# The last five down matrices of the second mixture stage: loaded whole instead of by column halves

## The chip, the cores and the metric

The kernel runs on one core of one Trainium2 chip. The metric is the device time of one execution in microseconds (us); a program of one core is as long as that core. TensorE is called PE here, its weight loads PEld, VectorE DVE, ScalarE ACT, GpSimd POOL, and SyncE, whose queue issues nearly all weight transfers, SP.

## The reference, cut to what matters

The program is a small backbone of two layers (a bidirectional state-space mixer, then differential attention), each followed by a grouped top-2 mixture of 16 experts. Everything is float32. The change lies at the very end, in the mixture of the second layer, which runs over 256 latent tokens:

```
def grouped_moe(h, router_w, router_b, w_gate, w_up, w_down):
    ...
    combine = jnp.sum(jax.nn.one_hot(idx, N_EXPERTS, dtype=F32) * wsel[..., None], axis=1).astype(h.dtype)
    out = jnp.zeros_like(hf)
    for e in range(N_EXPERTS):
        u = jax.nn.silu(hf @ w_gate[e]) * (hf @ w_up[e])
        out = out + combine[:, e:e + 1] * (u @ w_down[e])
    return out.reshape(shp)
...
        xl = xl + g2 * grouped_moe(hl2, router_w, router_b, moe_w_gate[i], moe_w_up[i], moe_w_down[i])
```

Each expert has a gate and an up matrix of 1024 x 512 and a down matrix of 512 x 1024. Each of the three is 2,097,152 bytes.

## The kernel before

The second mixture stage (`moe1`, an object of class `Moe`) sorts the 16 experts by the number of their tokens and calls them by rank, 0 to 15. The ranks are put into seven groups, 0 to 6. The three ranks 9, 10 and 11 form group 5 and the two ranks 12 and 13 form group 6; each rank has 32 columns of PE there. PE, DVE, ACT and SP each run a program of their own, written out in order, and meet at semaphores.

For a group `n` PE makes the gate product and the up product (`product`, the matmuls of L1776), transposes the activated result (`u_transpose`, L1785), makes the down product, and adds the rows into the output (`combine`, the matmuls of L1915, one each for two token tiles and two column halves; DVE adds them into `X` in L1925). DVE multiplies each half of the down product by the layer's gate before it is combined (`gated_half`, L2100).

The down product makes 1024 columns, in two halves of 512 (`NB`), since one bank of PSUM holds 512. For groups 5 and 6 each half is a call of its own, `down_half(pe, n, half)` (L1818), and `tensor_end` puts the calls in this order:

```
                self.down_half(pe, n - 1, 0)
                self.u_transpose(pe, n, n % 2)
                self.combine(pe, n - 1, (0, 1))
                self.down_half(pe, n - 1, 1)
                self.down_half(pe, n, 0)
                self.combine(pe, n - 1, (2, 3))
                self.combine(pe, n, (0, 1))
                self.down_half(pe, n, 1)
                self.combine(pe, n, (2, 3))
```

Here `n` is 6, the last group. These calls are the last that PE does; behind them DVE adds the last pieces, and SP stores the output (L2841).

All 48 matrices of the stage pass through nine slots of 16 KB per partition (six in `ring`, one in `arena`, one that is `hT`, and one split in three). `seq` is the order of the loads, and `after` names for each load the use that frees its slot. SP goes through `seq`, waits for that use (`used`) and issues the load. A whole matrix lies in DRAM so that each partition's 16 KB are in one piece.

The five last loads, the down matrices of groups 5 and 6, are called `tail` and are treated apart. `sync_rest` leaves them out of its loop and issues them behind it, group by group. For a group it waits first for the slots of all its matrices, then issues the left halves of all of them, then the right halves (L1748). A half is 1 MB, in pieces of 2 KB. `half_full` gives the semaphore and the value at which all matrices of the group have landed by that half, and `down_half` waits for this one value.

Of the kernel before, what the change touches and what calls it, by code (L numbers as in the profile page):

```python
# [23 lines left out]
D = 1024  # L24
# [3 lines left out]
NB = 512  # L28
# [68 lines left out]
def backbone(nc, x, c, ctx, c_ctx, ada_w, ada_b, norm1_g, norm2_g,  # L97
# [4 lines left out]
    with es:  # L102
# [3 lines left out]
        def sem(name):  # L106
            return es.enter_context(nc.semaphore(name))
# [28 lines left out]
        def slot(s, a):  # L136
            flat = ring[:, s, :] if s < SLOTS else (arena[:, 4096:8192], hT[:, :, :].rearrange("p k t -> p (k t)"))[s - SLOTS]
            return flat.rearrange("p (a b) -> p a b", a=a)
# [9 lines left out]
        full = [sem(f"slot{s}_full") for s in range(SLOTS + 3)]  # L148
        SPLIT = SLOTS + 2

        def split_pieces():

            flat = X[:, :, :].rearrange("p t n -> p (t n)")
            return flat[:, 0:2 * D], arena[:, 0:D], arena[:, 9216:9216 + D]

        def load(eng, s, src, a):
            if s != SPLIT:
                eng.dma_start(slot(s, a), src).then_inc(full[s], 16)
                return
            c, w_ = a // 4, SLOT // a  # L160
            for dst, k0, k1 in zip(split_pieces(), (0, 2 * c, 3 * c), (2 * c, 3 * c, 4 * c)):
                eng.dma_start(dst.rearrange("p (k n) -> p k n", n=w_), src[:, k0:k1, :]).then_inc(full[s], 16)

        def weight(s, a, k, part):

            if s != SPLIT:
                return slot(s, a)[:, k, part]
            x_, a0, a1 = split_pieces()
            at, w_ = k * (SLOT // a), SLOT // a
            base, off = (x_, at) if at < 2 * D else (a0, at - 2 * D) if at < 3 * D else (a1, at - 3 * D)  # L170
            return base[:, off:off + w_][:, part]

        def half_pieces(s, half):

            part = slice(half * NB, (half + 1) * NB)
            if s != SPLIT:
                return [(0, 4, slot(s, 4)[:, :, part])]
            return [(k0, k1, v.rearrange("p (k n) -> p k n", n=D)[:, :, part]) for v, k0, k1 in zip(split_pieces(), (0, 2, 3), (2, 3, 4))]

        def wait_full(pe, s, fill):  # L180

            n = 48 if s == SPLIT else 16
            pe.wait_ge(full[s], fill * n + n)
# [1056 lines left out]
        def carver(base, at):  # L1240

            def take(*shape):
                nonlocal at
                v = carve(base, at, *shape)
                at += int(np.prod(shape))
                assert at <= base.shape[1], at
                return v
            return take
# [11 lines left out]
        class Moe:  # L1260

            def __init__(self, tag, layer, tiles, order, ahead, slots, fills, before, norm_before, norm_bufs):
# [14 lines left out]
                G = self.ng = len(order)  # L1277
# [47 lines left out]
                for i, u_ in enumerate(self.seq):  # L1325
                    if i < len(slots):
                        s_ = slots[i]
                    else:
                        f = next(freed)
                        while self.place[f][0] >= SLOTS and closed[u_][0] > keep:  # L1330
                            f = next(freed)
# [3 lines left out]
                    loads[s_] += 1  # L1335
                self.last_slots = sorted(range(SLOTS), key=lambda s_: closed[self.holder[s_]][0])
                self.end_fills = loads
                self.tail = [(2, r) for g in (G - 2, G - 1) for r, _, _ in self.groups[g]] if self.masked else []
                self.copies = P // sum(w_ for _, _, w_ in self.groups[G - 1])
                assert len({self.place[u_][0] for u_ in self.tail}) == len(self.tail) and self.seq[len(self.seq) - len(self.tail):] == self.tail  # L1340
                assert not self.masked or (self.copies in (2, 4) and all(w_ == UNIT for g in self.groups[G - 2:] for _, _, w_ in g))
                halves = [sum(n % 2 == j for n in range(self.first, G)) for j in range(2)]
                kept = [0, 0] if self.masked else [G // 2, (G - 1) // 2]
# [26 lines left out]
                k = carver(arena, 16384)  # L1370
# [357 lines left out]
            def sync_rest(self, sp):  # L1728
                expert = {r: r for r in range(NPRE)}
                for m, r in self.seq[len(self.slots):]:  # L1730
                    if len(expert) == NPRE:
                        sp.wait_ge(*self.routed("PERM"))
                    if r not in expert:
                        expert[r] = sp.value_load(self.perm[0:1, r:r + 1], min_val=0, max_val=NE - 1)
                    if (m, r) in self.tail:
                        continue
                    src, a = self.weights(expert[r], m)
                    sp.wait_ge(*self.used(*self.after[(m, r)]))
                    load(sp, self.place[(m, r)][0], src, a)
                for i in range(2 if self.tail else 0):  # L1740
                    units = self.tail_units(i)
                    for u_ in units:
                        sp.wait_ge(*self.used(*self.after[u_]))
                    for half in range(2):
                        for m, r in units:
                            src, a = self.weights(expert[r], m)
                            for k0, k1, dst in half_pieces(self.place[(m, r)][0], half):
                                sp.dma_start(dst, src[:, k0:k1, half * NB:(half + 1) * NB]).then_inc(full[self.half_full(i, half)[0]], 16)  # L1748

            def tail_units(self, i):  # L1750

                first = len(self.groups[self.ng - 2])
                return self.tail[first:] if i else self.tail[:first]

            def half_full(self, i, half):

                s_, f = self.place[self.tail[2 * i + half]]
                pieces = sum(len(half_pieces(self.place[u_][0], half)) for u_ in self.tail_units(i))
                return s_, f * (48 if s_ == SPLIT else 16) + 16 * pieces

            def product(self, pe, n, m, dst, lhsT, part=slice(0, NB)):

# [38 lines left out]
            def down_half(self, pe, n, half):  # L1801

                s, at, i, lhsT = self.s, self.at, n - (self.ng - 2), uT[:, n % 2]
                if half == 0:
                    pe.wait_ge(s["uT_ready"], at["uT_ready"] + n + 1)
                    pe.wait_ge(s["ya"], at["ya"] + n)
                    pe.wait_ge(s["summed"], at["summed"] + 4 * (self.ng - 2))
                else:
                    pe.wait_ge(s["yb"], at["yb"] + n)
                s_, value = self.half_full(i, half)  # L1810
                pe.wait_ge(full[s_], value)
                copies = self.copies if i else 1
                each, width = KE // copies, P // copies
                for k in range(each):
                    for c_ in range(copies):
                        for r, col, _ in self.groups[n]:
                            kk_, row0 = c_ * each + k, c_ * width + col
                            m = pe.matmul(psum[row0:row0 + UNIT, 5 + half, :], lhsT[:, kk_, col:col + UNIT],  # L1818
                                          weight(self.place[(2, r)][0], KE, kk_, slice(half * NB, (half + 1) * NB)), start=(k == 0), stop=(k == each - 1))
                m.then_inc(s["down_mm" if half else "half_mm"], 1)  # L1820
# [1151 lines left out]
```

## Time and profile before

| what | value |
|---|---|
| time, median of 3 runs | 1316.1 us (1314.53 to 1317.07) |
| the profiled execution | 1313.23 us |
| its span, first to last instruction | 1311.6 us |
| PE busy | 1246.8 us, 95% of the span |
| chain that ended last: PE, DMA, DVE | 82%, 6%, 6% |
| DMA, mean over the span | 264 GB/s |
| granted PE clock, mean | 0.992 of full speed |

All times of events below are microseconds from the start of the span of the profiled execution. Idle time of PE counts only where it is the last wait of the chain. The DMA rate is the mean over the core's 16 DMA engines together, and must be read by stretch: the mean of the span says nothing about the end.

### The profile page before, as it was taken

What the parts mean: (1) busy time and instruction counts of PE and PEld (TensorE: products, weight loads), DVE (VectorE), ACT (ScalarE), POOL (GpSimd) and SP (SyncE); (2) the same over time, 40 slices, a digit from 0 to 9 for tenths busy, and PEclk for the clock granted to TensorE, in tenths of its full rate; (3) what the DMA queues carried; (4) which work ended last, traced back from release to release, by engine and by line L of the source; (5) the groups of instructions that cost most, each with busy time, mean ns of one, the idle gap of its engine ahead of it and who ended that gap; (6) DMA issues with size and microseconds to landing.
All of it is one profiled execution on the core that took longest, in us unless ns stands there. A gap on an engine that the chain in (4) does not pass through costs nothing.

```text
span 1311.6 us, 15029 instructions
## 1 busy us (share of the span) xinstructions
PE 1246.8 (95%) x5991; PEld 584.2 (45%) x5991; DVE 548.1 (42%) x902; ACT 379.2 (29%) x711; POOL 201.7 (15%) x192
## 2 busy tenths in 40 slices
PE   5899999999999999999999997899999899999977
PEld 3344444444445544574333432344444556444322
DVE  1448374655656412463111111662606755232213
ACT  2334667575757400201110100320115521000000
POOL 1001334343434310001000000311200300000000
PEclk9999999999999999999999999999999999999989
DMA  9233556666574583089999999970006237999997
GB/s 359 111 132 128 195 204 244 254 228 227 190 258 164 222 322 128 33 352 366 420 428 427 427 429 424 394 274 0 1 17 278 95 119 317 424 425 426 426 415 285
DMA packets 80495, 346.56 MB, mean 264 GB/s; under 512 B 9401, under 2 KB 27497, under 8 KB 65697
## 3 DMA queue, kind: packets, MB, share of 16 engines
q1 hardware_dynamic: 73643, 326.16, 63.4%
q10 hardware_dynamic: 4268, 10.44, 2.1%
q0 software_dynamic: 2512, 8.97, 1.7%
q8 instruction: 49, 0.80, 0.3%
q14 instruction: 23, 0.19, 0.0%
HBM read 336.36 MB, written 9.18 MB: 263 GB/s over the span
## 4 chain that ended last, share of the span: by engine, by line
PE 82%; DMA 6%; DVE 6%; ACT 2%; SPq 1%; issue 1%; ACTq 1%; POOL 0%; DVEq 0%; POOLq 0%
PE psum L1776 23%; PE psum L2566 10%; PE psum L802 10%; PE psum L813 8%; PE psum L1147 8%; DMA ring<-in_moe_w_down 5%; PE psum L327 3%; PE psum L1860 2%; PE psum L2618 2%; PE psum L846 2%; PE psum L866 1%; SPq L1748 1%; PE psum L1915 1%; PE psum L862 1%; DVE arena L1007 1%
## 5 line engine op out<-in xcount | busy, mean ns | idle before, releaser
L1776 PE MATMUL psum<-ring,arena 128*32 128x512 f32 (+2 forms) x1600 | 301.0, 599 | 13.2 <-DMA ring<-in_moe_w_down 8.0
L1776 PEld LDWEIGHTS psum<-ring,arena 128*32 128x32 f32 (+2 forms) x1600 | 90.1, 122 | 183.1 <-issue 163.0
L802 PE MATMUL psum<-hT,ring 128*128 128x512 f32 x384 | 169.7, 596 | 0.0
L2566 PE MATMUL psum<-ring,hT 128*128 128x512 f32 x320 | 138.9, 592 | 0.0
L1147 PE MATMUL psum<-ring 128*128 128x512 f32 x256 | 113.5, 601 | 1.3 <-ACT ring L961 1.3
L813 PE MATMUL psum<-hT,ring 128*128 128x512 f32 x256 | 112.5, 592 | 0.0
L802 PEld LDWEIGHTS psum<-hT,ring 128*128 128x128 f32 x384 | 71.3, 190 | 91.3 <-issue 91.3
L1007 DVE SCALAR_TENSOR_TENSOR arena<-arena,cols 128x512 f32<-128x512 f32 x96 | 92.0, 958 | 3.4
L2566 PEld LDWEIGHTS psum<-ring,hT 128*128 128x128 f32 x320 | 60.1, 190 | 73.0 <-issue 72.2
L1987 ACT ACTIVATE arena<-psum 128x512 f32<-128x512 f32 x17 | 18.1, 1067 | 215.7 <-PE psum L1776 215.7
L945 ACT ACTIVATE ring<-ring,dts 128x128 f32<-128x128 f32 x256 | 76.6, 389 | 0.5
L1147 PEld LDWEIGHTS psum<-ring 128*128 128x128 f32 x256 | 48.5, 192 | 60.4 <-issue 58.0
L1776 PE MATMUL psum<-arena 128*64 128x512 f32 (+2 forms) x192 | 74.2, 594 | 0.0
L1776 PE MATMUL psum<-hT,arena 128*64 128x512 f32 (+2 forms) x160 | 70.8, 595 | 0.8 <-DVE arena L2053 0.8
L813 PEld LDWEIGHTS psum<-hT,ring 128*128 128x128 f32 x256 | 47.4, 190 | 53.6 <-issue 53.6
L2036 DVE TENSOR_TENSOR arena<-arena,psum 128x512 f32<-128x512 f32 x17 | 18.2, 1068 | 109.7 <-PE psum L1776 109.7
L1037 DVE COPY X<-psum 128x256 f32<-128x256 f32 x16 | 6.8, 425 | 118.8 <-PE psum L846 118.8
L2646 ACT ACTIVATE arena<-psum 128x512 f32<-128x512 f32 x20 | 12.0, 598 | 116.6 <-PE psum L2566 116.6
L1093 POOL TENSOR_TENSOR arena<-arena,dts 128x512 f32<-128x512 f32 x32 | 38.9, 1236 | 39.0 <-ACT arena L927 35.8
L1084 POOL TENSOR_TENSOR ring<-ring,arena 128x512 f32<-128x512 f32 x16 | 20.4, 1275 | 149.5 <-ACT ring L938 149.5
L327 PE MATMUL psum<-arena,X 128*32 128x512 f32 x240 | 42.4, 605 | 0.0
L1997 ACT ACTIVATE arena<-psum 128x512 f32<-128x512 f32 x9 | 5.4, 598 | 120.5 <-PE psum L1776 120.5
(360 smaller groups left out, 1617.4 us busy)
## 6 DMA issues: line engine op xcount, KB each, us to landing
ring<-in_moe_w_gate SPq DMA_DIRECT2D x24, 2048.0 KB, 13.0
ring<-in_moe_w_up SPq DMA_DIRECT2D x23, 2048.0 KB, 17.6
ring<-in_moe_w_down SPq DMA_DIRECT2D x20, 2048.0 KB, 20.3
arena<-in_ada_w SPq DMA_DIRECT2D x60, 512.0 KB, 5.6
ring<-in_ssd_w_in SPq DMA_DIRECT2D x16, 1024.0 KB, 7.6
ring<-acs_d SPq DMA_DIRECT2D x16, 1024.0 KB, 6.9
ring<-in_da_w_in SPq DMA_DIRECT2D x6, 2048.0 KB, 18.5
ring<-in_ada_w SPq DMA_DIRECT2D x20, 512.0 KB, 4.9
```

What stands on the lines that cost most here:

```text
L327: m = pe.matmul(psum[32 * j:32 * j + 32, 7, :], c_sil[:, k, :], ada_buf[p % 2][j // 2][:, (j % 2) * NB:(j % 2 + 1) * NB], start=False, sto ...
L802: mm = pe.matmul(psum[:, bank, :], w_[:, k, c0:c0 + P], hT[:, k, :], start=(k == 0), stop=(k == KD - 1))
L813: mm = pe.matmul(psum[:, 1, :], zw[b % 2][:, k, (i % 2) * P:(i % 2 + 1) * P], hT[:, k, :], start=(k == 0), stop=(k == KD - 1))
L846: mm = pe.matmul(dst, Bt[:, c_, g * STATE:(g + 1) * STATE], src, start=True, stop=True)
L945: m = act.activation(x_, x_, ACT.Relu, scale=-1.0, bias=ebias[:, b:b + 1])
L1007: ins = v.scalar_tensor_tensor(out=o, in0=u_[:, :, tap:tap + SEG], scalar=cols[:, t_:t_ + 1], in1=o, op0=ALU.mult, op1=ALU.add)
L1093: pool.tensor_tensor(out=XW[:, :, n, :].rearrange("p c (h e) -> p c h e", h=2), in0=xtok[:, i % 2].rearrange("p c (h e) -> p c h e", h=2), ...
L1147: mm = pe.matmul(psum[:, wout_bank(n), :], yT[:, k, t * P:(t + 1) * P], slot((4 + k // KD, k // KD)[half], KD)[:, k % KD, :], start=(k == ...
L1776: mm = pe.matmul(psum[rows, dst, :], lhsT[:, k, rows], weight(s_, a, k, part), start=(k == 0), stop=(k == a - 1))
L1860: m = pe.matmul(psum[:, k // 4, (k % 4) * P:(k % 4 + 1) * P], self.norm.rows[t][:, k * P:(k + 1) * P], (token_mask[j] if n else self.mask0 ...
L2566: mm = pe.matmul(psum[:, 4 + m_ % 2, :], hT[:, k, t * P:(t + 1) * P], slot(qkv_slot[n], KD)[:, k, :], start=(k == 0), stop=(k == KD - 1))
L2618: mm = pe.matmul(psum[:, 4 + 2 * n + t, :], oT[:, k, t * P:(t + 1) * P], slot(out_slot[n], KD)[:, k, :], start=(k == 0), stop=(k == KD - 1))
```

## The change

The tail loses its special treatment on the side of the transfers. The five matrices are loaded whole, each behind the one use that frees its own slot, in the order of ranks 9, 10, 11, 12, 13. `down_half` waits for all matrices of its group to be whole, in either half. The products, DVE's work and the order of the calls in `tensor_end` stay as they are.

```
@@ sync_rest, tail_units, half_full
                     if r not in expert:
                         expert[r] = sp.value_load(self.perm[0:1, r:r + 1], min_val=0, max_val=NE - 1)
-                    if (m, r) in self.tail:
-                        continue
                     src, a = self.weights(expert[r], m)
                     sp.wait_ge(*self.used(*self.after[(m, r)]))
                     load(sp, self.place[(m, r)][0], src, a)
-                for i in range(2 if self.tail else 0):
-                    units = self.tail_units(i)
-                    for u_ in units:
-                        sp.wait_ge(*self.used(*self.after[u_]))
-                    for half in range(2):
-                        for m, r in units:
-                            src, a = self.weights(expert[r], m)
-                            for k0, k1, dst in half_pieces(self.place[(m, r)][0], half):
-                                sp.dma_start(dst, src[:, k0:k1, half * NB:(half + 1) * NB]).then_inc(full[self.half_full(i, half)[0]], 16)
...
@@ down_half
                     pe.wait_ge(s["yb"], at["yb"] + n)
-                s_, value = self.half_full(i, half)
-                pe.wait_ge(full[s_], value)
+                for r, _, _ in self.groups[n]:
+                    wait_full(pe, *self.fill(2, r))
```

On SP, the place is the end of the stage's loads, behind the last up matrix; `128x4096` is a whole matrix and `128x4x512` a half. Before, ten halves stand there:

```order
L158 DMA arena<-in_moe_w_up 128x4096 [waits moe_up_mm]
L1748 DMA ring<-in_moe_w_down 128x4x512 [waits moe_down_mm,moe_up_mm]
L1748 DMA hT<-in_moe_w_down 128x4x512
L1748 DMA ring<-in_moe_w_down 128x4x512
...
L1748 DMA hT<-in_moe_w_down 128x4x512
...
L1748 DMA ring<-in_moe_w_down 128x4x512 [waits moe_down_mm]
```

Now, at the same place on SP (the lines that only set registers are left out above):

```order
L158 DMA arena<-in_moe_w_up 128x4096 [waits moe_up_mm]
L158 DMA ring<-in_moe_w_down 128x4096 [waits moe_up_mm]
L158 DMA hT<-in_moe_w_down 128x4096 [waits moe_up_mm]
L158 DMA ring<-in_moe_w_down 128x4096 [waits moe_down_mm] x3
```

The first two matrices (ranks 9 and 10) no longer wait for a down product, and there are five transfers where there were ten.

On PE, the place is the end of the stage: the two halves of group 5's down product with the transposes and two combining matmuls between them, then the first half of group 6's. Ranks 9, 10, 11 lie in slots 5, 7 (`hT`) and 2, ranks 12 and 13 in slots 3 and 4. Before:

```order
L1818 MATMUL psum<-ring,arena 32x512 [waits moe_summed,slot5_full,moe_ya,moe_uT_ready]
...
L1785 MATMUL psum<-ident,arena 128x128 [waits moe_u_ready]
...
L1915 MATMUL psum<-arena 128x512 [waits moe_ya,moe_last_ready]
L1915 MATMUL psum<-arena 128x512 [waits moe_ya]
L1818 MATMUL psum<-ring,arena 32x512 [waits slot7_full,moe_yb]
...
L1818 MATMUL psum<-ring,arena 32x512 [waits moe_summed,slot2_full,moe_ya,moe_uT_ready]
```

Now, the same matmuls (a line number is 31 lower):

```order
L1787 MATMUL psum<-ring,arena 32x512 [waits slot5_full,slot7_full,moe_summed,slot2_full,moe_ya,moe_uT_ready]
...
L1754 MATMUL psum<-ident,arena 128x128 [waits moe_u_ready]
...
L1884 MATMUL psum<-arena 128x512 [waits moe_ya,moe_last_ready]
L1884 MATMUL psum<-arena 128x512 [waits moe_ya]
L1787 MATMUL psum<-ring,arena 32x512 [waits slot7_full,slot2_full,slot5_full,moe_yb]
...
L1787 MATMUL psum<-ring,arena 32x512 [waits slot3_full,moe_summed,slot4_full,moe_ya,moe_uT_ready]
```

Nothing has moved on PE. A semaphore that stood for one half of a group's matrices has become the semaphores of all of the group's slots, and these say that the matrices are whole.

## Rows read from the trace of the kernel before

**Rows 1.** The chain that ended last, in order of time, its end.

```profile
1281.99 15.32 DMA ring<-in_moe_w_down
...
1305.83 1.97 PE psum L1915 x4
...
1307.89 0.69 DVE X L1925
```

**Rows 2.** Stretches; the last three numbers are granted PE clock, DMA share, GB/s.

```profile
1200.00:1250.00 50.00, 47.48 (x341) 20.52 (x332) 13.22 (x21) 3.31 (x4) 0.00 (x0) 1.00 1.01 426
1250.00:1273.00 23.00, 17.37 (x93) 4.32 (x94) 1.61 (x3) 0.14 (x1) 0.00 (x0) 0.85 1.01 424
1273.00:1275.00 2.00, 2.00 (x5) 0.81 (x5) 0.84 (x2) 0.92 (x1) 0.00 (x0) 1.00 0.94 356
1275.00:1298.00 23.00, 19.25 (x104) 6.22 (x106) 7.36 (x11) 0.00 (x0) 0.00 (x0) 1.00 1.05 387
1298.00:1303.00 5.00, 5.00 (x28) 1.69 (x23) 2.76 (x4) 0.00 (x0) 0.00 (x0) 1.00 0.45 171
```

**Rows 3.** Timeline of PE, 1283 to 1312: start, us, instruction, [idle before].

```profile
1283.93 0.59 PE L1818 MATMUL psum<-ring,arena 128*32 128x512 f32 x1
...
1287.50 0.66 PE L1785 MATMUL psum<-ident,arena 128*128 128x128 f32 x4
1288.45 1.96 PE L1915 MATMUL psum<-arena 128*128 128x512 f32 x4 [0.30 <-DVE arena L2100]
1292.06 0.59 PE L1818 MATMUL psum<-ring,arena 128*32 128x512 f32 x1 [1.66 <-DMA ring<-in_moe_w_down]
...
1295.10 0.59 PE L1818 MATMUL psum<-ring,arena 128*32 128x512 f32 x1
1297.44 1.92 PE L1818 MATMUL psum<-ring,arena 128*32 128x512 f32 x16 [1.75 <-DMA ring<-in_moe_w_down]
1299.30 3.70 PE L1915 MATMUL psum<-arena 128*128 128x512 f32 x8
1302.93 1.92 PE L1818 MATMUL psum<-ring,arena 128*32 128x512 f32 x16
```

**Rows 4.** DMA issue at 1247.4: KB, us to landing; then SP's timeline.

```profile
arena<-in_moe_w_up SPq DMA_DIRECT2D x1, 2048.0 KB, 28.3
...
1247.38 0.33 SPq L158 DMA_DIRECT2D arena<-in_moe_w_up  x1
1264.23 0.69 SPq L1748 DMA_DIRECT2D ring<-in_moe_w_down  x1
```

**Rows 5.** Stretches around idle PE, columns as in rows 2 (first busy time is PE's).

```profile
828.60:831.20 2.60, 0.03 (x1) 0.00 (x1) 2.04 (x2) 2.51 (x4) 1.26 (x1) 1.00 1.03 400
832.00:835.70 3.70, 3.70 (x6) 1.54 (x5) 2.22 (x3) 0.00 (x0) 0.00 (x0) 0.56 1.03 401
...
1248.20:1252.30 4.10, 1.05 (x2) 0.14 (x2) 0.23 (x1) 0.00 (x0) 0.00 (x0) 1.00 1.03 440
1252.30:1254.97 2.67, 0.00 (x0) 0.00 (x0) 0.00 (x0) 0.00 (x0) 0.00 (x0) 0.50 0.95 405
1254.97:1259.10 4.13, 4.13 (x20) 0.99 (x24) 0.00 (x0) 0.00 (x0) 0.00 (x0) 0.50 1.03 436
...
1295.70:1297.40 1.70, 0.00 (x0) 0.00 (x0) 0.69 (x1) 0.00 (x0) 0.00 (x0) 1.00 1.05 388
```

**Rows 6.** Timeline of PEld: steps of one product at the two clocks.

```profile
1256.68 0.20 PEld L1776 LDWEIGHTS psum<-ring,arena 128*32 128x32 f32 x4 [0.66 <-issue]
1257.54 0.20 PEld L1776 LDWEIGHTS psum<-ring,arena 128*32 128x32 f32 x4 [0.66 <-issue]
...
1260.05 0.12 PEld L1776 LDWEIGHTS psum<-ring,arena 128*32 128x32 f32 x4 [0.31 <-issue]
1260.48 0.12 PEld L1776 LDWEIGHTS psum<-ring,arena 128*32 128x32 f32 x4 [0.31 <-issue]
```

More of the change, by code:

```diff
@@ L171, in weight @@
             return base[:, off:off + w_][:, part]
[L173 to L178, printed above, removed]
         def wait_full(pe, s, fill):
@@ L1337, in __init__ @@
                 self.end_fills = loads
-                self.tail = [(2, r) for g in (G - 2, G - 1) for r, _, _ in self.groups[g]] if self.masked else []
                 self.copies = P // sum(w_ for _, _, w_ in self.groups[G - 1])
-                assert len({self.place[u_][0] for u_ in self.tail}) == len(self.tail) and self.seq[len(self.seq) - len(self.tail):] == self.tail
                 assert not self.masked or (self.copies in (2, 4) and all(w_ == UNIT for g in self.groups[G - 2:] for _, _, w_ in g))
@@ L1739, in sync_rest @@
                     load(sp, self.place[(m, r)][0], src, a)
-                for i in range(2 if self.tail else 0):
-                    units = self.tail_units(i)
-                    for u_ in units:
-                        sp.wait_ge(*self.used(*self.after[u_]))
-                    for half in range(2):
-                        for m, r in units:
-                            src, a = self.weights(expert[r], m)
-                            for k0, k1, dst in half_pieces(self.place[(m, r)][0], half):
-                                sp.dma_start(dst, src[:, k0:k1, half * NB:(half + 1) * NB]).then_inc(full[self.half_full(i, half)[0]], 16)
[L1750 to L1759, printed above, removed]
             def product(self, pe, n, m, dst, lhsT, part=slice(0, NB)):
```

## The prediction

> **What bounds the kernel now.** I read the chain that ended last first, then its end in the timeline. The reader is to see one long wait for the last down matrices, then a run of PE and DVE work without any wait for a transfer [rows 1]. PE starts group 6's first half product at 1297.44, released by a DMA; from there to the end of the span (1311.6) it never waits for one again [rows 3]. So 14.2 us stand behind that moment, and the change reaches the end only by moving it.
>
> Second, the DMA rate by stretch. From 1200 to 1273 the engines are full at 424 to 426 GB/s. Then the rate falls to 387 and stays there [rows 2]. The five matrices are 10.49 MB; the stretches from 1273 to 1303 moved 2 x 356 + 23 x 387 + 5 x 171 = 10.47 MB. So the tail, and little else, flows from 1273.0 on, and 387 GB/s is the rate of halves in 2 KB pieces. Group 5's matrices are complete after 6.29 MB: 0.71 by 1275, the rest at 387, so at 1289.4; PE starts on them at 1292.06. Group 6's left halves are complete after 8.39 MB, at 1294.8; PE starts at 1297.44 [rows 3]. Both times 2.6 us lie between the mean stream's last byte and PE. I call this the lag: the slowest of 16 engines, the landing and the semaphore.
>
> Third, PE's clock, since the change lets PE stand still for longer. After 2.60 us of idle the next stretch ran at half the clock for most of its 3.70 us. After 4.10 us with only 1.05 us of work the clock fell to 0.50 (1.2 GHz) at 1252.3, and stayed there through 4.13 us of work. A gap of 1.70 us left it at 1.00 (2.4 GHz) [rows 5].
>
> **The change part by part.**
>
> *Stream.* The five matrices flow whole, as every load before them did, so I take 425 GB/s: 10.49 MB in 24.7 us, where 387 GB/s needs 27.1. It still begins at 1273.0: the transfers ahead of it are the same, and they keep the engines full. Bounds for the rate: 387 (the pieces were not the cause) and 426. I take 425, that of the nearest loads. The row shows 387 against 425 [rows 2]. The Trainium skill, "Perfetto Trace Analysis", section "DMA Optimizations", calls larger transfers the primary optimization where the DMA bounds. By it alone the sum would be 2.4 us less; that is a rival below.
>
> *Issues on SP.* Ten issues become five. Ranks 9 and 10 can go out right behind the load of 1247.38, not at 1264.23 [rows 4]. That could only help if the engines ran dry between, and they moved 424 GB/s there [rows 2]: the most it can give is (426 - 424)/426 of 23 us, 0.1 us. Nothing but the output stores stands behind on SP's queue. I take 0.
>
> *Waits of group 5.* Its first half product starts at 1283.93 today, and PE did not wait for it [rows 3]. Now it needs all of ranks 9, 10, 11: 6.29 MB at 425, from 1273.0, is 1287.8, and with the lag of 2.6 it is 1290.4. The transposes of group 6, two combining matmuls and the second half stand behind it on PE in program order; DVE's work follows PE. From the first half to the end of those matmuls is 1283.93 to 1288.45 + 1.96 = 6.5 us. The second half takes 1292.06 to 1295.10 and one step of 0.43 more, 3.5 us [rows 3, 6]. The second half's data is there already, so PE's path from 1290.4 is 10.0 us long and reaches group 6 at 1300.4. Today two waits of 1.66 and 1.75 us stand in this path; they go.
>
> *Waits of group 6.* Its first half now needs both matrices whole, the last byte: 1273.0 + 24.7 + 2.6 = 1300.3, where left halves alone landed for 1297.44. So the last transfer and PE's path come to the same moment, 1300.4: 3.0 us later than today. Three semaphores stand at a product where one stood; if each cost something, the bound is the 0.30 us of idle at 1288.45, which also holds PE's wait for DVE [rows 3]. I take 0.
>
> *Clock.* PE ends its last up product about 1283.9 and then idles to 1290.4, 6.5 us at a stretch. That is more than either idle that lost the clock [rows 5]. Then PE's path starts at half speed: a product's step of four lanes takes 0.86 us there and 0.43 at full clock [rows 6]. How long that lasts the rows bound: nothing is lost if the clock holds. In the stretch with a mean clock of 0.56, a share of 0.88 was slow (1 - 0.88/2 = 0.56), 3.3 us of work, which cost half of that, 1.6. The 4.13 us of work at 0.50 cost 2.1. If a whole slow stretch like that from 1252.3 to 1259.1 were work, it would cost 3.4. I take 2.1, the row with the longest idle and the same kind of product. The path is then 12.1 us, and group 6 starts at 1302.5; the last transfer, 2.2 us earlier, is hidden behind it.
>
> *Behind it.* The 14.2 us are the same instructions in the same order, with PE warm again. The right halves, which land today just before 1302.93 [rows 2, 3], are no longer a wait at all.
>
> *Sum.* 1302.5 - 1297.44 = +5.1 us: 3.0 for the wait for whole matrices (5.4 us for two more halves at 387, less 2.4 from the faster stream) and 2.1 for the clock. The profiled execution took 1313.23, 1.6 more than its span; it would take 1318.3. The median of the runs is 1316.1, 2.9 above that execution, so the prediction on the median is 1321.2.
>
> **The rivals.**
>
> *The clock holds.* Then group 6 starts at 1300.4 and the time is 1316.1 + 3.0 = 1319.1. For it: gaps of 1.7 us cost nothing [rows 5]. Against it: this gap is 6.5 us. Chance 0.12.
>
> *The rate does not rise.* If the slow end is not due to the 2 KB pieces, whole matrices also flow at 387: rank 11 lands for 1273.0 + 16.3 + 2.6 = 1291.9, and with 12.1 us of path group 6 starts at 1304.0, +6.6, 1322.7. For it: no stretch of the trace has whole matrices so late, where the queue runs out. Against it: the rate falls at the tail's first byte, 25 us before the queue is empty, and then stays level [rows 2]. Chance 0.06.
>
> *The lag is that of small pieces (not slower).* The place is the landing of rank 11. With no lag at all it would land at 1287.8, PE's path at full clock would end at 1297.8 and the last transfer land at 1297.7: +0.4, 1316.5, no change. It decides from a lag under 2.2 us, with the clock held; at half clock even no lag leaves +2.4. Against it: the last whole matrix ahead of the tail was issued at 1247.38 and landed 28.3 us later, at 1275.7, when its last byte had passed at 1273.0: a lag of 2.7 for large pieces too [rows 2, 4]. Chance 0.07.
>
> *The stream's gain reaches the end.* If the kernel's end hung on the last byte, the time would be 1316.1 - 2.4 = 1313.7. Against it: PE does not wait for the last halves at 1302.93 [rows 3], and what stands behind the last byte grows from one half product to all of group 6. That page's rule asks for this outcome. Chance 0.02.
>
> *Slower still.* The half clock lasts for the whole of a slow stretch, 6.8 us: +6.4, 1322.5. Chance 0.08, apart from the forecast.
>
> **How the numbers follow.** The forecast has 0.65; its own range is +4.6 (loss 1.6) to +5.9, 1320.7 to 1322.0. Together with the clock that holds, the rate that does not rise and the long slow stretch that is 0.91, from 1319.1 to 1322.7. Medians of three spread over 1314.53 to 1317.07, so about 1 us is added on either side: 1318.0 to 1323.5. A measurement of this kernel can tell 0.2%, 2.6 us, from no change. Slower by more: 0.65 + 0.06 + 0.08 and two thirds of 0.12, 0.87. Within: the rest of 0.12 and most of 0.07, 0.10. Faster: 0.03.
>
> **What would show it.** In the profile after: 420 GB/s or more through the end, and the DMA share down about 2.4 us before 1303; PE idle from about 1283.9 to 1290.4 at group 5's first half, released by a DMA; a granted clock of 0.5 for some 4 us behind it; almost no gap between group 5's second half and group 6's first, which starts near 1302.5; 14.2 us from there to the end. I am wrong if group 5's first half starts before 1289, if the clock stays at 1.0 through the gap, or if group 6's first half waits for a DMA after 1302.

## The result, and the profile after

The changed kernel takes 1320.24 us (median of 22 runs, 1315.92 to 1327.03) against 1316.36 us before, run beside it (22 runs, 1312.35 to 1321.11). The ratio is 1.0028, with a 95% interval of 1.0017 to 1.0039: slower by 3.9 us. The profiled execution took 1317.62 us, with a span of 1316.0 us.

First, the end of the chain that ended last, in order of time (start, us, what), which answers to [rows 1]:

```profile
1265.02 25.97 DMA ring<-in_moe_w_down
...
1291.12 5.03 PE psum L1787 x24
...
1297.02 1.96 PE psum L1884 x4
1298.97 5.28 PE psum L1787 x40
1304.25 3.63 PE psum L1884 x8
1307.88 1.90 PE psum L1787 x16
```

The last DMA on the chain now ends at group 5's first half product, not at group 6's. `L1787 x40` is group 5's second half and group 6's first half in one piece: no wait parts them any more.

Second, PE's timeline from its last up product on, which answers to [rows 3] (line numbers are 31 lower):

```profile
1281.77 2.75 PE L1745 MATMUL psum<-arena 128*32 128x512 f32 x12
1291.12 1.03 PE L1787 MATMUL psum<-ring,arena 128*32 128x512 f32 x1 [6.61 <-DMA ring<-in_moe_w_down]
...
1297.02 1.96 PE L1884 MATMUL psum<-arena 128*128 128x512 f32 x4 [0.30 <-DVE arena L2069]
1298.90 0.62 PE L1787 MATMUL psum<-ring,arena 128*32 128x512 f32 x1
...
1304.18 3.70 PE L1884 MATMUL psum<-arena 128*128 128x512 f32 x8
1307.81 1.93 PE L1787 MATMUL psum<-ring,arena 128*32 128x512 f32 x16
```

One wait of 6.61 us has taken the place of the two of 1.66 and 1.75 us. Behind it PE waits for no transfer. Combining for group 6 starts at 1304.18; the product ahead of it started 1.86 us earlier before (1297.44 to 1299.30 in [rows 3]), so group 6 starts at 1302.3.

Third, stretches of the end; the last three numbers are granted PE clock, DMA share and GB/s, as in [rows 2, 5]:

```profile
1250.00:1273.70 23.70, 17.21 (x93) 4.36 (x94) 1.61 (x3) 0.21 (x1) 0.00 (x0) 0.86 1.01 425
1273.70:1296.00 22.30, 15.69 (x68) 4.68 (x66) 4.47 (x6) 0.85 (x1) 0.00 (x0) 0.85 1.01 428
1296.00:1300.00 4.00, 3.70 (x20) 1.50 (x20) 2.98 (x5) 0.00 (x0) 0.00 (x0) 1.00 0.52 217
1285.00:1286.90 1.90, 0.00 (x0) 0.00 (x0) 0.58 (x1) 0.00 (x0) 0.00 (x0) 1.00 0.99 423
1286.90:1287.90 1.00, 0.00 (x0) 0.00 (x0) 0.00 (x0) 0.00 (x0) 0.00 (x0) 0.61 1.00 426
1287.60:1291.00 3.40, 0.00 (x0) 0.00 (x0) 0.00 (x0) 0.00 (x0) 0.00 (x0) 0.50 1.01 429
1291.10:1293.90 2.80, 2.78 (x12) 0.86 (x15) 0.00 (x0) 0.00 (x0) 0.00 (x0) 0.50 1.00 427
1294.00:1302.00 8.00, 7.70 (x49) 2.48 (x46) 2.98 (x5) 0.00 (x0) 0.00 (x0) 1.00 0.52 219
```

The tail flows at 428 GB/s where it flowed at 387, and is through by 1300 instead of 1303. The clock fell to 0.50 (1.2 GHz) within the wait and stayed there through the first 2.8 us of work behind it.

Fourth, SP's issues, which answer to [rows 4]:

```profile
1248.53 0.33 SPq L158 DMA_DIRECT2D arena<-in_moe_w_up  x1
1248.95 0.38 SPq L158 DMA_DIRECT2D ring<-in_moe_w_down  x1
1249.43 0.93 SPq L158 DMA_DIRECT2D hT<-in_moe_w_down  x1
1265.02 1.28 SPq L158 DMA_DIRECT2D ring<-in_moe_w_down  x3
```

**How the traces are compared.** The profiled executions differ by some us before the tail begins (the runs of the kernel before alone spread over 9 us), so I measure the tail from a point in it: DVE's start on the last up product's result, ahead of which PE and DVE do the same work in all kernels here. I call it the anchor. Before:

```profile
1283.93 1.07 DVE L2036 TENSOR_TENSOR arena<-arena,psum 128x512 f32<-128x512 f32 x1 [5.95 <-PE psum L1776]
```

After:

```profile
1284.56 1.02 DVE L2005 TENSOR_TENSOR arena<-arena,psum 128x512 f32<-128x512 f32 x1 [5.95 <-PE psum L1745]
```

From that point to group 6's combining it is 1299.30 - 1283.93 = 15.4 us before and 1304.18 - 1284.56 = 19.6 after, +4.2. To the end of the span it is 1311.6 - 1283.93 = 27.7 and 1316.0 - 1284.56 = 31.4, +3.7, which is nearly the 3.9 of the medians.

### The profile page after: what moved, and what is told of

Its sections match the earlier page's. It is cut to its first block, busy times and chain, and to the rows that moved or that the text cites. A ratio compares the mean times of both kernels' runs of the same rounds, so it can differ in the third digit from the quotient of the medians.

```text
span 1316.0 us, 15014 instructions
## 1 busy us (share of the span) xinstructions
PE 1247.6 (95%) x5991; PEld 584.1 (44%) x5991; DVE 548.6 (42%) x902; ACT 379.1 (29%) x711; POOL 201.1 (15%) x192
## 4 chain that ended last, share of the span: by engine, by line
PE 80%; DMA 9%; DVE 6%; ACT 2%; ACTq 1%; issue 1%; POOL 0%; SPq 0%; DVEq 0%; POOLq 0%
PE psum L1745 21%; PE psum L2535 10%; PE psum L795 10%; PE psum L806 8%; PE psum L1140 8%; DMA ring<-in_moe_w_down 6%; PE psum L320 3%; PE psum L1829 2%; PE psum L2587 2%; PE psum L839 2%; PE psum L859 1%; PE psum L1884 1%; PE psum L855 1%; PE psum L1787 1%; DVE arena L1000 1%; PE psum L816 1%
## 5 line engine op out<-in xcount | busy, mean ns | idle before, releaser
L1956 ACT ACTIVATE arena<-psum 128x512 f32<-128x512 f32 x17 | 18.2, 1068 | 215.7 <-PE psum L1745 215.7
## 6 DMA issues: line engine op xcount, KB each, us to landing
ring<-in_da_w_in SPq DMA_DIRECT2D x6, 2048.0 KB, 17.8
```

## The experiments

The theory was that of the prediction: group 5's first half now waits for rank 11, the wait costs the clock, and PE's path from there hides everything that the last transfers do. Its rivals were that group 6's wait for whole matrices is what costs, that the pieces of 2 KB are not what held the stream at 387 GB/s, and that the clock costs nothing. For every run the table gives the anchor, group 5's first half product, group 6's first combining matmul, and the span's end, each a row of that run's timeline. An expectation that counts to "group 6's first half" ends 1.86 us ahead of the table's combining.

| kernel | anchor | group 5 | combining 6 | span | anchor to combining 6 | anchor to end | group 5 to combining 6 |
|---|---|---|---|---|---|---|---|
| before | 1283.93 | 1283.93 | 1299.30 | 1311.6 | 15.4 | 27.7 | 15.4, with two waits |
| changed | 1284.56 | 1291.12 | 1304.18 | 1316.0 | 19.6 | 31.4 | 13.1 |
| e1, column halves by rank | 1285.47 | 1293.68 | 1307.42 | 1319.2 | 22.0 | 33.7 | 13.7 |
| e2, row halves by rank | 1287.95 | 1294.72 | 1309.11 | 1320.8 | 21.2 | 32.9 | 14.4 |
| e3, PE kept busy | 1290.87 | 1297.42 | 1309.11 | 1320.8 | 18.2 | 29.9 | 11.7 |
| e4, only group 5 whole | 1287.20 | 1293.80 | 1308.25 | 1320.2 | 21.1 | 33.0 | 14.5 |
| e5, only group 6 whole | 1284.70 | 1284.69 | 1306.13 | 1318.6 | 21.4 | 33.9 | 21.4, with two waits |
| e6, products by row halves | 1291.51 | 1293.17 | 1310.21 | 1317.6 | 18.7 | 26.1 | other order |

**e1: the changed kernel with each tail matrix cut into column halves, order and waits by rank as they are.**

```
-                    load(sp, self.place[(m, r)][0], src, a)
+                    s_ = self.place[(m, r)][0]
+                    if m == 2 and any(r == q for g in self.groups[-2:] for q, _, _ in g) and self.masked:
+                        for half in range(2):
+                            part = slice(half * NB, (half + 1) * NB)
+                            sp.dma_start(slot(s_, 4)[:, :, part], src[:, :, part]).then_inc(full[s_], 16)
+                        continue
+                    load(sp, s_, src, a)
```

In `down_half` the count that PE waits for is raised to both halves of each matrix (not shown), in e2 as well.

> The changed kernel, but each of the five matrices comes as two column halves (2 KB pieces, ten transfers), still in the order of ranks, and a product still waits for whole matrices. Measure: from the end of the stage's last up product (DVE's next multiplication starts) to PE's first matmul of group 6's first half: 17.8 us in the changed kernel, 13.5 before. My theory (the 2 KB pieces cost the rate): 387 GB/s over the tail, rank 11 lands 6.29 MB / 387 - 6.29 / 425 = 1.5 us later, the stretch is 19.3 us, and the time 1.5 us over the changed kernel's. Rival (the left-right order over all matrices of a group, or waiting for its slots together, cost the rate): 425 GB/s, 17.8 us, the changed kernel's time.

Measured: 1321.96 us (median of 10, 1319.89 to 1324.53), ratio 1.0036, interval 1.0018 to 1.0054. Stretches of its trace, ahead of the tail, in the tail, and the work behind the wait:

```profile
1250.00:1274.00 24.00, 16.57 (x92) 4.08 (x92) 1.89 (x4) 0.00 (x0) 0.00 (x0) 0.86 1.01 423
1276.00:1298.00 22.00, 13.75 (x59) 4.05 (x60) 3.92 (x6) 0.00 (x0) 0.00 (x0) 0.77 1.05 387
1293.70:1297.70 4.00, 4.00 (x15) 1.04 (x18) 0.00 (x0) 0.00 (x0) 0.00 (x0) 0.50 1.05 387
```

PE's timeline at the wait:

```profile
1293.68 1.03 PE L1794 MATMUL psum<-ring,arena 128*32 128x512 f32 x1 [8.25 <-DMA ring<-in_moe_w_down]
```

The 387 GB/s are back, and the wait grew from 6.61 to 8.25 us, +1.64 (6.29 MB at 387 instead of 428 GB/s are 16.3 - 14.7 = 1.6 us). So the theory's cause stands. To group 6's first half it was 22.0 - 1.86 = 20.1 us from the anchor, more than expected; the other 0.7 us beside the changed kernel's 17.8 is slow clock: 4.0 us of work at 0.50 where it was 2.8.

**e2: the same, but each matrix cut by rows, so that a half is in pieces of 8 KB.**

```
-                            part = slice(half * NB, (half + 1) * NB)
-                            sp.dma_start(slot(s_, 4)[:, :, part], src[:, :, part]).then_inc(full[s_], 16)
+                            part = slice(2 * half, 2 * half + 2)
+                            sp.dma_start(slot(s_, 4)[:, part, :], src[:, part, :]).then_inc(full[s_], 16)
```

> As the run with two column halves by rank, but each matrix is cut by rows of the contraction: two transfers of 1 MB with pieces of 8 KB. My theory (pieces): 425 GB/s, 17.8 us from the last up product to group 6's first half, the changed kernel's time. Rival (ten transfers of 1 MB instead of five of 2 MB cost the rate): 387 GB/s, 19.3 us, +1.5 us.

Measured: 1322.85 us (10 runs, 1318.44 to 1327.3), ratio 1.0039, interval 1.0019 to 1.0059. Stretches of its trace: the tail, and the work behind the wait:

```profile
1278.00:1300.00 22.00, 15.18 (x63) 4.57 (x64) 4.40 (x6) 0.00 (x0) 0.00 (x0) 0.77 1.01 421
...
1294.80:1299.80 5.00, 5.00 (x18) 1.23 (x21) 0.00 (x0) 0.00 (x0) 0.00 (x0) 0.50 1.01 419
```

Ten transfers of 1 MB in pieces of 8 KB flow at 421 GB/s. So it is the pieces, not the number of the transfers, that held the tail at 387. PE's timeline at the wait:

```profile
1294.72 1.03 PE L1794 MATMUL psum<-ring,arena 128*32 128x512 f32 x1 [6.82 <-DMA ring<-in_moe_w_down]
```

The wait is near the changed kernel's, but from the anchor to group 6's first half it was 21.2 - 1.86 = 19.3 us, 1.5 more than in the changed kernel. That is the figure which the rival named, but not for the rival's reason: the rate is that of the theory, the wait adds only 0.2 us, and the other 1.3 us lie behind it, where this time at least 5 us of work ran at 0.50.

**e3: the changed kernel, with PE kept busy through the wait by matmuls that nobody reads.**

```
+                keep_busy(pe, 0, 26)
                 self.down_half(pe, n - 1, 0)
```

> The changed kernel with 26 products of 128x128 that nobody reads on PE (some 5.8 us) between the last up product and the wait for group 5's matrices. My theory (the idle PE loses its clock, and the path from rank 11's landing to group 6 is what sets the end): the clock stays at 1.0, the path takes 10.0 us instead of 11.2, the stretch from the last up product to group 6's first half is 16.6 us, 1.2 us less than 17.8, and the time is 1.2 us less. Rival (the last transfer binds, the clock is hidden behind it): the stretch stays at 17.8 us and PE waits for a DMA ahead of group 6.

Measured: 1320.58 us (12 runs, 1317.28 to 1324.2), ratio 1.0025, interval 1.0006 to 1.0043. PE's timeline, with the filler first:

```profile
1290.76 6.07 PE L280 MATMUL psum<-ones,ident 128*128 128x128 f32 x52
1297.42 0.59 PE L1787 MATMUL psum<-ring,arena 128*32 128x512 f32 x1 [0.59 <-DMA ring<-in_moe_w_down]
...
1309.11 3.70 PE L1884 MATMUL psum<-arena 128*128 128x512 f32 x8
```

Its stretch behind the wait:

```profile
1297.40:1301.00 3.60, 3.58 (x25) 1.08 (x25) 0.00 (x0) 0.00 (x0) 0.00 (x0) 1.00 1.00 428
```

The clock held at 1.00 (2.4 GHz), rank 11 landed no earlier (6.55 us behind the anchor, 6.56 in the changed kernel), and from group 5's first half to group 6's combining it took 11.7 us instead of 13.1. From the anchor to group 6's first half that is 18.2 - 1.86 = 16.4 us. So the clock's part is 1.4 us in the changed kernel's trace. The same 11.7 put the loss at 2.1 in e1, 2.7 in e2 and 2.8 in e4. In the time itself the 1.2 us that were expected are 0.1%. The ratio, 1.0025 where the changed kernel has 1.0028, does not show them, and the intervals could not tell them from nothing; the verdict rests on the trace. The trace also shows how near the last transfer is: it landed 35.3 us behind its issue at 1271.7, so at 1307.0, and group 6 began at 1309.11 - 1.86 = 1307.25.

**e4: the kernel before, with only group 5 loaded whole and waited for whole.** In `sync_rest` the tail's own loop is left to group 6, and `down_half` waits for group 5 as in the changed kernel:

```
-                for i in range(2 if self.tail else 0):
+                for i in ((1,) if self.tail else ()):
...
-                s_, value = self.half_full(i, half)
-                pe.wait_ge(full[s_], value)
+                if i:
+                    s_, value = self.half_full(i, half)
+                    pe.wait_ge(full[s_], value)
+                else:
+                    for r, _, _ in self.groups[n]:
+                        wait_full(pe, *self.fill(2, r))
```

> Built on the kernel before: only group 5's three matrices are loaded whole and waited for whole; group 6 keeps its column halves. Measured from DVE's start of the multiplication after the last up product to the start of group 6's first half product: 13.5 us in the kernel before, 17.8 in the changed one. Theory (group 5's wait for whole matrices sets the path, group 6's costs nothing beside it): the same as the changed kernel, about 17.8 (16.4 if PE's clock holds, 19.3 if the slow clock lasts as long as in e2_rows_by_rank), with one DMA wait of PE of some 6 to 7 us ahead of group 5's first half and none ahead of group 6; from the anchor to the end of the span about 31. Rival (it is group 6's wait for whole matrices that costs): about 13.5, and a span's end 27.7 after the anchor, as before.

Measured: 1321.07 us (10 runs, 1318.89 to 1324.89) beside 1317.13 for the kernel before, ratio 1.0034, interval 1.0016 to 1.0052. PE's timeline:

```profile
1293.80 1.03 PE L1822 MATMUL psum<-ring,arena 128*32 128x512 f32 x1 [6.64 <-DMA ring<-in_moe_w_down]
...
1308.25 3.70 PE L1919 MATMUL psum<-arena 128*128 128x512 f32 x8
```

Its stretches: group 5's whole matrices, then group 6's halves (with the end of group 5's last matrix in the first 2 us), then the clock within the wait and behind it:

```profile
1274.00:1288.00 14.00, 13.16 (x52) 4.05 (x48) 4.25 (x6) 1.06 (x1) 0.00 (x0) 1.00 1.00 424
1289.00:1300.00 11.00, 6.21 (x24) 1.54 (x24) 0.00 (x0) 0.00 (x0) 0.00 (x0) 0.69 1.02 386
1287.80:1292.00 4.20, 0.00 (x0) 0.00 (x0) 0.42 (x1) 0.00 (x0) 0.00 (x0) 1.00 0.97 402
1292.80:1293.80 1.00, 0.01 (x1) 0.04 (x2) 0.00 (x0) 0.00 (x0) 0.00 (x0) 0.50 1.02 377
1293.80:1298.80 5.00, 5.00 (x18) 1.29 (x21) 0.00 (x0) 0.00 (x0) 0.00 (x0) 0.50 1.05 387
```

One wait for a transfer, 6.64 us, as in the changed kernel, and none ahead of group 6. The whole cost of the change is here with half of the change: the rival that group 6's wait is what costs falls. From the anchor to group 6's first half it is 21.1 - 1.86 = 19.2 us, near the upper figure of the expectation, and to the end 33.0 where about 31 was expected: the clock ran low through at least 5 us of the work behind the wait.

**e5: the kernel before, with only group 6 whole.** The wait is shown; SP's loop issues group 6's two loads whole, behind group 5's halves (not shown):

```
-                s_, value = self.half_full(i, half)
-                pe.wait_ge(full[s_], value)
+                if i == 0:
+                    s_, value = self.half_full(i, half)
+                    pe.wait_ge(full[s_], value)
+                else:
+                    for r, _, _ in self.groups[n]:
+                        wait_full(pe, *self.fill(2, r))
```

> Built on the kernel before: only group 6's two matrices are loaded whole and waited for whole; group 5 keeps its column halves. Theory (either wait alone would cost about 3 us or more; the two overlap in the changed kernel): group 5's 6.29 MB flow at 387 GB/s and group 6's 4.19 MB at 425, so the last transfer lands at 1273.0 + 16.3 + 9.9 + 2.6 = 1301.8 and PE, which has finished group 5 at about 1296, waits for it some 5 to 6 us ahead of group 6's first half, and may lose its clock there; anchor to group 6's first half about 17.8, to the end of the span 32 (33 to 34 with a slow clock behind the wait). Rival (group 6 whole costs nothing): 13.5 and 27.7 as in the kernel before.

Measured: 1322.52 us (10 runs, 1320.28 to 1327.81), ratio 1.0047, interval 1.0029 to 1.0064. PE's timeline at its two waits for transfers:

```profile
1292.81 0.59 PE L1830 MATMUL psum<-ring,arena 128*32 128x512 f32 x1 [1.64 <-DMA ring<-in_moe_w_down]
...
1302.56 3.64 PE L1830 MATMUL psum<-ring,arena 128*32 128x512 f32 x16 [6.12 <-DMA ring<-in_moe_w_down]
1306.13 4.30 PE L1927 MATMUL psum<-arena 128*128 128x512 f32 x8
```

Its stretches: group 5's halves, group 6's whole matrices, and group 6's work behind the wait:

```profile
1274.00:1289.00 15.00, 14.87 (x72) 4.92 (x70) 5.14 (x8) 0.69 (x1) 0.00 (x0) 1.00 1.05 389
1290.00:1298.00 8.00, 4.80 (x27) 1.27 (x25) 2.07 (x3) 0.00 (x0) 0.00 (x0) 1.00 1.03 431
...
1302.60:1306.60 4.00, 4.00 (x17) 1.08 (x18) 0.34 (x1) 0.00 (x0) 0.00 (x0) 0.50 0.00 0
```

Group 6's first half starts 1302.56 - 1284.70 = 17.9 us behind the anchor, as expected to 0.1 us, and the low clock behind the wait makes the end 33.9. So group 6's wait by itself delays group 6 as much as the whole change does (17.8); in the changed kernel it lies beside PE's path from rank 11's landing and adds nothing. The two traces also show both rates within one execution, and the other way round: 424 and then 386 GB/s in e4, 389 and then 431 in e5.

**e6: built on the kernel before. The tail's transfers are cut by rows instead of columns (pieces of 8 KB, still landing in halves, group by group), and PE multiplies each row half as it lands, both column halves of the product.**

```
-                    for half in range(2):
+                    for kh in range(2):
+                        part = slice(2 * kh, 2 * kh + 2)
...
-                            for k0, k1, dst in half_pieces(self.place[(m, r)][0], half):
-                                sp.dma_start(dst, src[:, k0:k1, half * NB:(half + 1) * NB]).then_inc(full[self.half_full(i, half)[0]], 16)
+                            sp.dma_start(slot(self.place[(m, r)][0], 4)[:, part, :], src[:, part, :]).then_inc(full[self.half_full(i, kh)[0]], 16)
...
-                self.down_half(pe, n - 1, 0)
                 self.u_transpose(pe, n, n % 2)
-                self.combine(pe, n - 1, (0, 1))
-                self.down_half(pe, n - 1, 1)
-                self.down_half(pe, n, 0)
-                self.combine(pe, n - 1, (2, 3))
...
+                self.down_part(pe, n - 1, 0)
+                self.down_part(pe, n - 1, 1)
+                self.combine(pe, n - 1)
+                self.down_part(pe, n, 0)
+                self.down_part(pe, n, 1)
+                self.combine(pe, n)
```

DVE's calls are put into the same order (not shown).

> A version of its own, built on the kernel before: the five matrices come by halves of their rows (8 KB pieces), group by group; for each half that has landed PE makes both column halves of the product so far, with the sum left open in PSUM, and finishes them with the second half; group 6's transposes go first, and group 5's four combining matmuls before group 6. My theory (rate by pieces, and the work behind the last landing is what counts): the tail flows at 425 GB/s, its last transfer lands 27.3 us behind the tail's first byte (2.4 less than before), and behind it stand one quarter product of each half (1.9 us), four combining matmuls (3.9), DVE and the store (some 3): 9 to 10 us; the time is 2 us less than before and 5 to 6 less than the changed kernel's. Rival (small landings cost more waits than they hide, or PE's clock falls again between the pieces): the time of the kernel before or more.

Measured: 1314.37 us (12 runs, 1313.35 to 1319.36) beside 1316.18 for the kernel before, ratio 0.9979, interval 0.9962 to 0.9997. PE's timeline at its waits for transfers:

```profile
1298.20 0.62 PE L1818 MATMUL psum<-ring,arena 128*32 128x512 f32 x1 [1.39 <-DMA ring<-in_moe_w_down]
...
1308.17 1.92 PE L1818 MATMUL psum<-ring,arena 128*32 128x512 f32 x16 [0.85 <-DMA ring<-in_moe_w_down]
```

Its stretches, of the tail and of the first of these waits:

```profile
1280.00:1302.00 22.00, 19.48 (x98) 6.16 (x98) 6.28 (x10) 1.06 (x1) 0.00 (x0) 1.00 1.01 420
1296.90:1298.10 1.20, 0.00 (x0) 0.00 (x0) 0.00 (x0) 0.00 (x0) 0.00 (x0) 1.00 1.02 416
```

The tail keeps nearly the rate of whole matrices (420 GB/s) and PE still begins at the first half that lands. Its waits are 2.2 us together, the clock holds, and the end of the span is 26.1 us behind the anchor: 1.6 less than before, 5.3 less than the changed kernel. The profiled execution itself is a long one (span 1317.6, its anchor at 1291.51), so only the distance from the anchor is read from it. By its times the version is faster than the changed kernel (the intervals of the two ratios do not meet), and faster than the kernel before by 0.2%, with an interval that ends just below 1. It changes the pieces, the order within the product and the order of PE's and DVE's calls together, so the gain is that of all three; no run gives the share of each.

## Why the prediction was right, and where its sizes were off

The forecast was 1321.2 us, the measurement 1320.24; the rise was forecast at 5.1 us and measured at 3.9. The steps came out as follows.

- **Stream:** forecast 425 GB/s, measured 428; the tail ended about as forecast, 2.4 us of transfer saved. e1 and e2 show that the pieces of 2 KB were the cause, so the rival that the rate does not rise fell for the reason given.
- **Issues on SP:** ranks 9 and 10 went out at 1248.95 and 1249.43, some 15 us earlier, and the rate ahead of the tail was 425 where it was 424 [rows 2]. Worth nothing, as taken.
- **Wait of group 5:** forecast 6.5 us of idle PE, measured 6.61. With the whole end 0.6 us later in this execution (anchor 1284.56 for 1283.93, and the last up matrix landed 27.8 us behind its issue at 1248.53, at 1276.3 for 1275.7), the tail starts at about 1273.6, 6.29 MB at 428 last until 1288.3, and PE started at 1291.12: a lag of 2.8 us, forecast 2.6. Matrices in one piece have the same lag as halves, so the rival of a smaller lag fell. What the lag consists of no run shows.
- **Wait of group 6:** forecast hidden, and hidden: there is no wait for a DMA behind 1291.12. The last matrix landed 34.8 us behind its issue at 1265.9, so at 1300.7, 1.6 us ahead of group 6's start at 1302.3 (forecast 2.2). With the clock held, PE's path and the last landing would come nearly to the same moment, as the prediction had it: in e3 they are 0.25 us apart. The three semaphores cost nothing that the rows show (the idle of 0.30 us ahead of group 5's combining is the same).
- **Clock:** forecast 2.1 us lost, with bounds of 0, 1.6 and 3.4. The trace of the changed kernel lost 1.4 (13.1 against 11.7 in e3), below the inner bound of 1.6. The mechanism was right, the term was mis-sized for this trace, and the reason is in how it was sized: I took the work that one row showed at 0.50, as if a wait of this length always left as much. In four traces with waits of 6.6 to 8.3 us the loss was 1.4, 2.1, 2.7 and 2.8. The forecast is on the median, and 1.4 is from one execution, whose granted clock over the whole span is 0.990, where the median of the changed kernel's 22 runs is 0.988 (0.991 before, 35 runs beside e1; 0.990 in e3). These means agree with a clock that falls in most runs of the changed kernel and is held by the filler, and the median run may have lost more than 1.4; how much is not shown.
- **Path and sum:** forecast 12.1 us from group 5's first half to group 6's, measured 13.1 - 1.86 = 11.2; group 6 came 4.2 us later than before by the anchor, forecast 5.1. The waits account for 6.6 - 3.4 = 3.2 (forecast 3.0), the clock for 1.4 (2.1), and 0.3 came back: PE's path without its waits for transfers was 15.4 - 3.4 = 12.0 us up to combining before, and 11.7 in e3.
- **Behind it:** forecast 14.2 us unchanged, measured 1316.0 - 1302.3 = 13.7. Up to the last combining the two traces agree to 0.1 us; the difference lies in the output's stores (1311.6 - 1307.89 = 3.7 us behind DVE's last start before [rows 1], 1316.0 - 1312.78 = 3.2 after). No run here tells why. e1 to e4 also end 13.5 to 13.8 us behind group 6's start, but they all contain a part of the change, so whether it is scatter of the one execution of before or an effect of the change stays open.
- **The stream's gain reaches the end:** this rival fell. The Trainium skill, "Perfetto Trace Analysis", section "DMA Optimizations", asks for larger transfers where the DMA bounds. The transfers did become faster, 428 for 387 GB/s, and the kernel slower: what PE waits for is the landing of the piece that it needs first, and waiting for whole matrices puts that later by more than the rate puts it earlier. e6 has the higher rate without that wait, and is the faster one.

So in the changed kernel the loss runs through group 5's first half waiting for rank 11 as a whole (e4 has all of it alone), and group 6's wait adds nothing to it. But undoing only group 5's part would not win the time back: e5 is that kernel, with group 5's halves at 389 GB/s again, and its end lies 33.9 us behind the anchor, against 31.4 in the changed kernel. Either wait alone is enough, and their prices do not add.

## What to carry to other kernels

The rate of a stream and the time at which its first usable part lands are two different things: before joining transfers at the end of a kernel, work out the landing that each product waits for, and what PE does until then. If the small pieces cost rate, cut the transfer along the axis that keeps long pieces, and order the product so that it uses the parts as they land (here by rows of the contracted axis, as in e6) instead of waiting for all of it. Add the slow clock behind a new long wait as a range, not as one value.

## What the runs showed of the hardware that was not expected

- The same wait costs different amounts through the clock. In the wait of group 5 and behind it, the granted clock was 1.00, then 0.50, then 1.00 again (the moments are read from stretches of 0.2 to 0.4 us):

| kernel | PE idle from | 0.50 from | group 5 starts | 1.00 again from | lost to the clock |
|---|---|---|---|---|---|
| changed | 1284.5 | 1287.1 | 1291.12 | 1293.9 | 1.4 |
| e1 | 1285.4 | 1287.6 | 1293.68 | 1297.9 | 2.1 |
| e2 | 1287.9 | 1290.0 | 1294.72 | 1300.2 | 2.7 |
| e4 | 1287.2 | 1292.6 | 1293.80 | 1299.4 | 2.8 |

The loss is half of the time from group 5's start to the clock's return (2.8, 4.2, 5.5 and 5.6 us). The moment of the fall alone does not give it: in e4 the clock fell 5.4 us behind PE's last work, in e2 only 2.1, and both lost about the same, because in e2 the clock stayed low for longer. What sets the two moments was not tried.

- Pieces of 2 KB flow at 386 to 389 GB/s, of 8 KB at 420 to 421, whole matrices at 424 to 431, in the same stretch of the program; ten transfers in 8 KB pieces come within 10 GB/s of five whole matrices, so the number of the transfers makes little difference beside the pieces.
- Issuing halves holds SP for long. In e1 (2 KB pieces), where nothing behind it needed the queue before the output's stores, the timeline of SP shows:

```profile
1249.66 14.85 SPq L1732 DMA_DIRECT2D ring<-in_moe_w_down  x2
...
1276.45 16.25 SPq L1732 DMA_DIRECT2D ring<-in_moe_w_down  x6
```

In e2, with pieces of 8 KB, it was held as well:

```profile
1253.59 10.22 SPq L1732 DMA_DIRECT2D hT<-in_moe_w_down  x2
...
1267.90 12.39 SPq L1732 DMA_DIRECT2D ring<-in_moe_w_down  x6
```

Three whole matrices took 1.28 us in the changed kernel. What holds SP no run shows. No cost of it shows either: the tails of e1 and e2 flowed with a DMA share of 1.05 and 1.01.
